# A convolution and pooling mixer layer on eight cores: another tail for the last row blocks, weights contiguous in HBM, the sample's pool products ahead of row block 7's scaling, and the second block's v chunks in two column parts

## The chip, the cores and the metric

One Trainium2 chip, eight cores, one program. Each core takes one of the eight prompt sequences (2048 positions of 1024 channels) and 16 of the 128 sample sequences (4 positions each). The time is device microseconds of the slowest core. No core talks to another.

## The reference

One decoder layer, for the prompt (8 x 2048 x 1024) and for the sample (128 x 4 x 1024), with the same weights:

```python
h = x * rsqrt(mean(x * x) + 1e-6) * norm_g
b, c, u, z_a, v, z_b = split(h @ w_in)            # 1024 -> 6 x 512
cu = c * u
y_a = b * (w0*cu[t-2] + w1*cu[t-1] + w2*cu[t]) * silu(z_a)
pooled = window_mean(v, 2|4|8|16 by group of 128 channels) - v
y_b = (pooled @ pool_w[group]) * pool_scale * silu(z_b)
y = x + concat(y_a, y_b) @ w_out                  # 1024 -> 1024
out = y * rsqrt(mean(y * y) + 1e-6) * final_g
```

The last rows of `cu` and `v` go out as new states; the sample's windows begin with states that come in.

## The kernel before, in words

**Tiling.** The prompt's 2048 rows are 16 row blocks of 128 positions (`gs` 0 to 15); four of them make a block `b` of 512 columns. The sample's 64 rows are `gs` 16, block `S`, and are worked with block 0. Each row block of x is 128 x 1024 in float32 and lives in one of eight tiles `xt`, where it also becomes the output. A row block is squared and summed on ScalarE (`square`, L594), POOL takes the power -0.5 (`rstd`, L987), VectorE scales it by row and gain into bfloat16 (`normalise`, L755), and it is turned over into `hT` (1024 channels on partitions): by TensorE for row blocks 0 to 3 and 16, and by a transposing DMA from SyncE's queue for the others (`flip`, L1114).

**Projections.** For each block TensorE makes 24 chunks of 128 channels x 512 columns: `v` for the groups 3, 2, 1, 0, then `zb` for the same, then `u, c, za, b` for j = 0 to 3 (`project`, L452, eight matmuls each). In block 0 the first chunks are made in parts of 384 and 128 columns (`project_first`, L428), so that they can start before row block 3 is there. Chunks take the four PSUM banks `pP` in turn; ScalarE takes `v`, `zb`, `u` and `za` out of them, VectorE `c` and `b`. From `v` POOL makes the window sums (L1027), VectorE the differences (`pool_diff`, L776), TensorE the group maps (`pool_map`, L462, in the bank `pW`), and VectorE scales them into `mix` (`pool_out`, L795). The convolution is ScalarE's first tap (L686) and VectorE's L816 to L827.

**Outputs.** `project_out` (L506) makes a unit (`gs`, h): 128 rows x 512 columns, eight matmuls; the units take the banks pO0, pO1, pP2 and pP3 in turn. Row block 15 has three units: 512 columns, then twice 256. `residual` (L843) adds a unit to x, ScalarE squares the row block, POOL takes the power, `out_norm` (L873) scales it by `rh` and `fgb` (final_g on all partitions), and SyncE stores it (`store_y`, L1124).

**The order is written out by hand**, one list for each engine; waits are semaphore counts. What matters around the change:

- After block 0, VectorE runs normalise(6), residual(0, 1), normalise(7), residual(1, 1), then four `pool_out` of the sample, then residual(2, 1), out_norm(0) and so on. TensorE runs the other output units of block 0, then the sample's output matmuls (L501), which need these four `pool_out`, then block 1's `v` chunks, each of which needs the flips of row blocks 4 to 7 (L448). SyncE issues flip(7) when normalise(7) is done, and the store of row block 0 next.
- POOL's own DMA queue carries, in this order, x 2 and 3, the first two weight pieces, other weight pieces, `pw`, the pool states, x 4 and 5 between the two halves of `w_out`, x 6 and 7, `fgb` and the sample again. The weights are float32 in HBM, [128, 24576] for `w_in` and [128, 8192] for `w_out`; a piece is a range of columns of these, and the DMA writes it as bfloat16.
- The tail, row block 15: its left 512 columns are squared on ScalarE (L601); POOL takes the root of that sum and writes it into a column beside x (L1093), so that the square of the right 512 columns, that column and the epsilon column (L606) sums the whole row; POOL takes the power (L987). Meanwhile VectorE multiplies the left half by `fgb` (`times_fg_last`, L847) and does out_norm(14); then ScalarE scales the left half (`scale_last`, L613) and stores it from its own queue (L616), while VectorE scales the right half (`out_norm_last`, L854) and SyncE stores that (L1174). SyncE stores 14 ahead of it.

## Time and profile before

| what | us |
|---|---|
| three runs of the program | 258.25, 260.39, 279.44; median 260.39 |
| the profiled execution, its own time | 258.85 |
| its slowest core, span | 257.3 |
| spans of the eight cores | 256.3 to 257.3 |

The span is from the first to the last instruction of a core; the execution's own time is 1.55 us above the slowest span. The page is of core 0. Its slices show TensorE nearly full from 6 to 250 us and the DMA engines nearly full until 84 us. In the rows below, a row begins with its start or its line; "[0.56 <- X]" is idle time of the engine in front of the instruction and what ended it. PE is TensorE, DVE VectorE, ACT ScalarE, POOL GpSimd, and SPq the queue processor of SyncE.

### The profile page before, as it was taken

To read this page: it belongs to the slowest core of one execution; us is meant where nothing else is said; L and a number is where in the kernel's file an instruction comes from. 1 tells how busy PE (TensorE), PEld (TensorE's weight loads), DVE (VectorE), ACT (ScalarE), POOL (GpSimd) and SP (SyncE) were. 2 spreads that over 40 slices of the span, in tenths; PEclk is the share of its full clock that TensorE was granted. 3 is DMA by queue.
4 is the path that set the end of the run, shared out by engine and by line. 5 is a ranking of instruction groups with operands and counts; after the bars stand their busy time and mean duration, and the time that the engine had idled before them with its cause. 6 is when DMAs were issued, how large, how long until landed. Compare 5 with 4: busy or idle time off the path is not lost.

```text
span 257.3 us, 4283 instructions; the slowest of 8 cores (256.3 to 257.3 us)
## 1 busy us (share of the span) xinstructions
PE 244.3 (95%) x1319; PEld 115.7 (45%) x1343; DVE 157.2 (61%) x264; ACT 95.0 (37%) x181; POOL 92.6 (36%) x123
## 2 busy tenths in 40 slices
PE   6889999999999999999999999999999999999990
PEld 2345555555444444444444444444444444444450
DVE  2662227868869564968676327867776106776474
ACT  3635432334336564332134463423133322222142
POOL 5585885026114689000012785000014860000022
PEclk9999999999999999999999999999999999999997
DMA  6999999999998699300135860101034200000034
GB/s 151 230 169 165 167 176 204 167 171 248 184 233 184 161 359 239 68 0 16 26 99 208 260 170 4 41 0 43 4 122 163 86 3 0 0 0 3 0 140 187
DMA packets 22920, 31.19 MB, mean 121 GB/s; under 512 B 15361, under 2 KB 16145, under 8 KB 22386
## 3 DMA queue, kind: packets, MB, share of 16 engines
q0 software_dynamic: 3760, 13.21, 27.0%
q1 hardware_dynamic: 18992, 17.45, 23.9%
q8 instruction: 11, 0.18, 0.3%
q10 hardware_dynamic: 146, 0.27, 0.3%
q14 instruction: 11, 0.09, 0.1%
HBM read 27.05 MB, written 9.24 MB: 141 GB/s over the span
## 4 chain that ended last, share of the span: by engine, by line
PE 69%; DMA 17%; POOL 5%; issue 3%; DVE 2%; ACT 1%; POOLq 0%; DVEq 0%; ACTq 0%
PE pP L452 50%; DMA xt<-xp 17%; PE pO L506 8%; PE pP L506 7%; PE pP L428 3%; POOL s2buf L1027 1%; PE pW L462 1%; PE pO L501 1%; POOL s4buf L1027 1%; ACT junk L594 1%; POOL xt L975 1%; DVE xt L843 1%; POOL s16buf L1027 0%; POOL rx L987 0%; POOLq L119 0%
## 5 line engine op out<-in xcount | busy, mean ns | idle before, releaser
L452 PE MATMUL pP<-hT,w_in_bf 128*128 128x512 bf16 x720 | 163.2, 379 | 1.1
L452 PEld LDWEIGHTS pP<-hT,w_in_bf 128*128 128x128 bf16 x736 | 70.9, 98 | 83.7 <-issue 0.9
L594 ACT ACTIVATE junk<-xt 128x1025 bf16<-128x1025 f32 (+1 forms) x32 | 33.9, 1061 | 52.8 <-DVE xt L843 37.0
L987 POOL TENSOR_TENSOR rh<-ssh,neghalf 128x1 f32<-128x1 f32 x16 | 10.3, 645 | 98.6 <-ACT junk L594 97.6
L805 DVE TENSOR_TENSOR cu_ext<-pP,cu_ext 128x512 f32<-128x512 f32 x16 | 11.1, 692 | 39.2 <-PE pP L452 39.1
L506 PE MATMUL pO<-w_out_bf,mix 128*128 128x512 bf16 (+1 forms) x134 | 30.0, 373 | 0.1
L506 PE MATMUL pP<-w_out_bf,mix 128*128 128x512 bf16 (+1 forms) x125 | 27.8, 372 | 0.2
L686 ACT ACTIVATE A<-cu_ext,consts_sb 128x512 f32<-128x512 f32 x16 | 11.5, 722 | 35.6 <-DVE cu_ext L805 33.2
L755 DVE SCALAR_TENSOR_TENSOR xsb<-xt,rx,gb 128x1024 bf16<-128x1024 f32 (+1 forms) x13 | 18.3, 1405 | 8.4 <-POOL rx L987 8.4
L987 POOL TENSOR_TENSOR rx<-ssx,neghalf 128x1 f32<-128x1 f32 (+1 forms) x17 | 9.8, 577 | 37.8 <-ACT junk L594 37.8
L662 ACT ACTIVATE cu_ext<-pP 128x512 f32<-128x512 f32 x16 | 9.6, 598 | 37.1 <-PE pP L452 28.3
L873 DVE SCALAR_TENSOR_TENSOR xt<-xt,rh,fgb 128x1024 f32<-128x1024 f32 x15 | 20.6, 1377 | 1.9 <-POOL rh L987 1.9
L1027 POOL TENSOR_TENSOR s2buf<-v_ext 128x526 f32<-128x526 f32 (+3 forms) x16 | 18.9, 1183 | 3.0 <-ACT v_ext L641 1.5
L506 PEld LDWEIGHTS pO<-w_out_bf,mix 128*128 128x128 bf16 x136 | 13.2, 98 | 14.7
L1027 POOL TENSOR_TENSOR s4buf<-s2buf 128x524 f32<-128x524 f32 (+5 forms) x15 | 18.4, 1225 | 2.2
L506 PEld LDWEIGHTS pP<-w_out_bf,mix 128*128 128x128 bf16 x128 | 12.5, 98 | 14.5
L843 DVE TENSOR_TENSOR xt<-pO,xt 128x512 f32<-128x512 f32 (+1 forms) x17 | 11.1, 670 | 8.2 <-PE pO L506 8.2
L653 ACT ACTIVATE sbz<-pP 128x512 f32<-128x512 f32 x16 | 9.5, 596 | 13.8 <-PE pP L452 13.6
L843 DVE TENSOR_TENSOR xt<-pP,xt 128x512 f32<-128x512 f32 (+1 forms) x16 | 10.6, 670 | 4.9 <-PE pP L506 4.8
L816 DVE SCALAR_TENSOR_TENSOR A<-cu_ext,consts_sb,A 128x512 f32<-128x512 f32 x16 | 12.9, 806 | 1.1 <-ACT A L686 0.9
L819 DVE SCALAR_TENSOR_TENSOR A<-cu_ext,consts_sb,A 128x512 f32<-128x512 f32 x16 | 12.4, 773 | 1.7
L776 DVE SCALAR_TENSOR_TENSOR pooled<-s16buf,v_ext 128x512 bf16<-128x512 f32 x4 | 2.8, 692 | 15.8 <-POOL s16buf L1027 15.8
(104 smaller groups left out, 199.8 us busy)
## 6 DMA issues: line engine op xcount, KB each, us to landing
yp<-xt SPq DMA_DIRECT2D x15, 512.0 KB, 3.6
xt<-xp SPq DMA_DIRECT2D x10, 512.0 KB, 5.1
xt<-xp POOLq DMA_DIRECT2D x6, 512.0 KB, 26.0
w_in_bf<-w_in POOLq DMA_DIRECT2D x8, 256.0 KB, 11.9
w_in_bf<-w_in POOLq DMA_DIRECT2D x4, 512.0 KB, 18.8
w_in_bf<-w_in POOLq DMA_DIRECT2D x2, 1024.0 KB, 16.3
w_out_bf<-w_out POOLq DMA_DIRECT2D x2, 1024.0 KB, 28.3
fgb<-fg POOLq DMA_DIRECT2D x1, 512.0 KB, 37.0
```

Of the source, the lines that this page charges most:

```text
L452: ins = t.matmul(bank[:, 0:n], lhsT=w_in[:, off + kc * width:off + kc * width + 128], rhs=hT_of(b)[:, kc, 0:n], start=(kc == 0), stop=(kc ...
L506: ins = t.matmul(out_bank(gs, h)[0:m, 0:n], lhsT=mix_of(b)[:, kc, c0:c0 + m], rhs=w_out[:, side, kc, lo:lo + n], start=(i == 0), stop=(i = ...
L594: t.activation(out=junk[0:m, 0:D + 1], in_=with_eps(gs), func=AF.Square, scale=1.0 / ROOT_D, accum_out=dst[0:m, gs:gs + 1]).then_inc(a_sq. ...
L686: t.activation(out=A_of(b, j), in_=cu(b, j, 0, ntok(b)), func=AF.Copy, scale=cw[:, 3 * j:3 * j + 1]).then_inc(a_t1.up((b, j)), 1)
L755: t.scalar_tensor_tensor(out=xsb(gs)[0:m, :], in0=xtile(gs)[0:m, :], scalar=rx[0:m, gs:gs + 1], in1=gb[0:m, :], op0=ALU.mult, op1=ALU.mult ...
L805: t.tensor_tensor(out=cu_new(b, j), in0=bank_of(c), in1=cu_new(b, j), op=ALU.mult).then_inc(d_ch.up(c), 1)
L816: t.scalar_tensor_tensor(out=A, in0=cu(b, j, u, u + n), scalar=cw[:, 3 * j + 1:3 * j + 2], in1=A, op0=ALU.mult, op1=ALU.add).then_inc(d_ow ...
L819: t.scalar_tensor_tensor(out=A, in0=cu(b, j, 2 * u, 2 * u + n), scalar=cw[:, 3 * j + 2:3 * j + 3], in1=A, op0=ALU.mult, op1=ALU.add).then_ ...
L843: t.tensor_tensor(out=x, in0=out_bank(gs, h)[0:m, 0:cs.stop - cs.start], in1=x, op=ALU.add).then_inc(d_th.up((gs, h)), 1)
L873: t.scalar_tensor_tensor(out=xtile(gs)[0:m, :], in0=xtile(gs)[0:m, :], scalar=rh[0:m, gs:gs + 1], in1=fgb[0:m, :], op0=ALU.mult, op1=ALU.m ...
L987: t.tensor_tensor(out=dst[0:m, gs:gs + 1], in0=src[0:m, gs:gs + 1], in1=neghalf[0:m, :], op=ALU.pow).then_inc(done.up(gs), 1)
L1027: ins = t.tensor_tensor(out=wsb[ww][:, lo:hi], in0=in0, in1=in1, op=ALU.add)
```

## The change

Four things:

1. **VectorE's order after block 0**: the four `pool_out` of the sample come before normalise(7) instead of after residual(1, 1).
2. **Block 1's v chunks**: `project_first` becomes `project_part(b, i, lo, hi)`; block 1 makes the first 384 columns of its v chunks 3, 2, 1, then their last 128 columns, then chunk 0 whole. A part waits for the flips of its own columns only.
3. **Weights**: in HBM each piece of `w_in` and each half of `w_out` is one contiguous run, rows of a partition one behind the other. The host lays them out so.
4. **The tail**: unit (15, 1) is now the columns 768 to 1023 and (15, 2) the columns 512 to 767. ScalarE squares the left half, then columns 768 to 1023 with the epsilon column; VectorE adds the two sums, squares 512 to 767 itself and adds that (`square_middle`); POOL takes the power of this sum (`root_last`). The root of the left sum is gone. Row block 14 is multiplied by `fgb` on POOL (`times_fg(14)`, into the sample's old x tile, ahead of POOL's rstd for 14) and scaled on ScalarE (`scale_14`, ahead of `scale_last`), and SyncE stores it after row block 15's right half.

```diff
-    win_d = din("w_in", [128, W_TOT]).ap()
+    win_d = din("w_in", [128 * W_TOT]).ap()
...
-    wout_d = din("w_out", [128, NKC * D]).ap()
+    wout_d = din("w_out", [2, 128, NKC * 512]).ap()
...
-                return slice(256 + 256 * h, 512 + 256 * h)
+                return slice(1024 - 256 * h, 1280 - 256 * h)
...
-            def project_first(i, lo, hi):
-
-                c = (0, "v", i)
-                bank = pP[PLACE[c]]
+            def project_part(b, i, lo, hi):
+
+                c = (b, "v", i)
+                bank = pP[PLACE[c] % 4]
                 if PLACE[c] < 2:
                     pe.wait_ge(d_g.sem, d_g.n(PLACE[c]))
-                for gs in range(lo // 128, hi // 128):
-                    evacuated(gs)
+                if b > 0:
+                    was = CHUNKS[PLACE[c] - 4]
+                    pe.wait_ge(evac(was).sem, evac(was).n(was))
+                    if i < 2:
+                        pe.wait_ge(d_th.sem, d_th.n(last_in_bank(b - 1, 1 - i)))
+                for gs in range(4 * b + lo // 128, 4 * b + hi // 128):
+                    if b == 0:
+                        evacuated(gs)
+                    else:
+                        pe.wait_ge(*flipped(gs))
                 piece, off, width = W_TABLE[COLS["v"] + 128 * i]
                 pe.wait_ge(m_w[piece], 16)
                 for kc in range(NKC):
                     ins = t.matmul(bank[:, lo:hi], lhsT=w_in[:, off + kc * width:off + kc * width + 128],
-                                   rhs=hT[0][:, kc, lo:hi], start=(kc == 0), stop=(kc == NKC - 1))
+                                   rhs=hT[b % 2][:, kc, lo:hi], start=(kc == 0), stop=(kc == NKC - 1))
                 if hi == 512:
                     ins.then_inc(pe_ch.up(c), 1)
...
-                for g in GS_DOWN:
-                    project(b, "v", g)
+                if b == 1:
+                    for lo, hi in ((0, 384), (384, 512)):
+                        for g in (3, 2, 1):
+                            project_part(b, g, lo, hi)
+                    project(b, "v", 0)
+                else:
+                    for g in GS_DOWN:
+                        project(b, "v", g)
...
-                act.wait_ge(a_sq.sem, a_sq.n(("h half", 15)) - 1)
-                t.activation(out=junk[:, 0:512], in_=xt[7][:, 0:512], func=AF.Square,
-                             accum_out=ssh[:, 17:18]).then_inc(a_sq.up(("h half", 15)), 1)
-                act.wait_ge(d_th.sem, d_th.n((15, 2)))
-                act.wait_ge(p_half.sem, p_half.n(15))
-                act.wait_ge(a_sq.sem, a_sq.n(("h", 15)) - 1)
-                t.activation(out=junk[:, 0:514], in_=xt_all[:, 7, 512:D + 2], func=AF.Square, scale=1.0 / ROOT_D,
-                             accum_out=ssh[:, 15:16]).then_inc(a_sq.up(("h", 15)), 1)
+                act.wait_ge(a_sq.sem, a_sq.n(("h left", 15)) - 1)
+                t.activation(out=junk[:, 0:512], in_=xt[7][:, 0:512], func=AF.Square, scale=1.0 / ROOT_D,
+                             accum_out=ssh[:, 17:18]).then_inc(a_sq.up(("h left", 15)), 1)
+                act.wait_ge(d_th.sem, d_th.n((15, 1)))
+                act.wait_ge(a_sq.sem, a_sq.n(("h end", 15)) - 1)
+                t.activation(out=junk[:, 0:257], in_=xt_all[:, 7, 768:D + 1], func=AF.Square, scale=1.0 / ROOT_D,
+                             accum_out=ssh[:, 15:16]).then_inc(a_sq.up(("h end", 15)), 1)
+
+            def scale_14():
+
+                act.wait_ge(p_fg.sem, p_fg.n(14))
+                act.wait_ge(p_rh.sem, p_rh.n(14))
+                t.activation(out=xt[6][:, :], in_=xt_s[:, :], func=AF.Copy, scale=rh[:, 14:15]).then_inc(a_y.up(14), 1)
...
             square_last()
+            scale_14()
             scale_last()
...
+            def square_middle():
+
+                dve.wait_ge(a_sq.sem, a_sq.n(("h end", 15)))
+                t.tensor_tensor(out=ss_end[:, 0:1], in0=ssh[:, 15:16], in1=ssh[:, 17:18],
+                                op=ALU.add).then_inc(d_ss.up("left"), 1)
+                dve.wait_ge(d_th.sem, d_th.n((15, 2)))
+                t.scalar_tensor_tensor(out=wsb[4][:, 0:256], in0=xt[7][:, 512:768], scalar=1.0 / D,
+                                       in1=xt[7][:, 512:768], op0=ALU.mult, op1=ALU.mult,
+                                       accum_out=ss_end[:, 1:2]).then_inc(d_ss.up("middle"), 1)
+                dve.wait_ge(d_ss.sem, d_ss.n("middle"))
+                t.tensor_tensor(out=ss_end[:, 2:3], in0=ss_end[:, 0:1], in1=ss_end[:, 1:2],
+                                op=ALU.add).then_inc(d_ss.up("all"), 1)
...
             residual(0, 1)
+            for g in GS_DOWN:
+                pool_out(S, g, pW[:, g * 64:(g + 1) * 64], (S, "all"))
             normalise(7)
             residual(1, 1)
-            for g in GS_DOWN:
-                pool_out(S, g, pW[:, g * 64:(g + 1) * 64], (S, "all"))
             residual(2, 1)
...
+            square_middle()
             dve.wait_ge(d_th.sem, d_th.n((15, 0)))
             times_fg_last()
-            out_norm(14)
             out_norm_last()
...
-                t.dma_start(out=w_in[:, lo:hi], in_=win_d[:, lo:hi]).then_inc(m_w[k], 16)
+                t.dma_start(out=w_in[:, lo:hi],
+                            in_=win_d[128 * lo:128 * hi].rearrange("(p c) -> p c", p=128)).then_inc(m_w[k], 16)
...
-                            in_=wout_d[:, h * NKC * 512:(h + 1) * NKC * 512]).then_inc(m_wo[h], 16)
+                            in_=wout_d[h]).then_inc(m_wo[h], 16)
...
+            def times_fg(gs):
+
+                pool.wait_ge(m_fg, 16)
+                pool.wait_ge(d_xs.sem, d_xs.n(16))
+                pool.wait_ge(a_sq.sem, a_sq.n(("x", 16)))
+                pool.wait_ge(d_th.sem, d_th.n((gs, 1)))
+                t.tensor_tensor(out=xt_s[:, :], in0=xt[gs % NXS][:, :], in1=fgb[:, :],
+                                op=ALU.mult).then_inc(p_fg.up(gs), 1)
+
+            def root_last():
+
+                pool.wait_ge(d_ss.sem, d_ss.n("all"))
+                t.tensor_tensor(out=rh[:, 15:16], in0=ss_end[:, 2:3], in1=neghalf[:, :],
+                                op=ALU.pow).then_inc(p_rh.up(15), 1)
...
                 for s in range(4 if b < 3 else 3):
+                    if (b, s) == (3, 2):
+                        times_fg(14)
                     rstd("h", 4 * b + s)
-            pool.wait_ge(a_sq.sem, a_sq.n(("h half", 15)))
-            t.tensor_tensor(out=xt_all[:, 7, D + 1:D + 2], in0=ssh[:, 17:18], in1=half[:],
-                            op=ALU.pow).then_inc(p_half.up(15), 1)
-            rstd("h", 15)
+            root_last()
...
-                sp.wait_ge(d_ty.sem, d_ty.n(gs))
+                if gs == 14:
+                    sp.wait_ge(a_y.sem, a_y.n(gs))
+                else:
+                    sp.wait_ge(d_ty.sem, d_ty.n(gs))
...
-            for gs in range(12, 15):
+            for gs in range(12, 14):
                 store_y(gs)
             sp.wait_ge(d_ty.sem, d_ty.n((15, 1)))
             t.dma_start(out=yp[15 * 128:16 * 128, 512:D], in_=xt[7][:, 512:D]).then_inc(m_y[7], 16)
+            store_y(14)
...
-        for (c0, n) in subs:
-            outs.append(w[:, c0:c0 + n].reshape(NKC, 128, n).transpose(1, 0, 2).reshape(128, NKC * n))
-    return np.ascontiguousarray(np.concatenate(outs, axis=1))
+        rows = [w[:, c0:c0 + n].reshape(NKC, 128, n).transpose(1, 0, 2).reshape(128, NKC * n) for (c0, n) in subs]
+        outs.append(np.concatenate(rows, axis=1).reshape(-1))
+    return np.ascontiguousarray(np.concatenate(outs))
```

## Rows read from the trace of the kernel before

**Rows 1.** Part 1 of the page: busy time, share of the span, instructions, core 0.

```profile
PE 244.3 (95%) x1319; PEld 115.7 (45%) x1343; DVE 157.2 (61%) x264; ACT 95.0 (37%) x181; POOL 92.6 (36%) x123
```

**Rows 2.** Timeline, core 0, 75 to 84 us: start us, us, instruction, idle before.

```profile
77.62 1.28 DVE L755 SCALAR_TENSOR_TENSOR xsb<-xt,rx,gb 128x1024 bf16<-128x1024 f32 x1 [0.37 <-POOL rx L987]
...
79.42 0.85 DVE L795 SCALAR_TENSOR_TENSOR mix_s<-pW,consts_sb,sbz_s 128x64 bf16<-128x64 f32 x4
...
79.95 1.92 PE L501 MATMUL pO<-w_out_bf,mix_s 128*64 128x512 bf16 x16 [0.56 <-DVE mix_s L795]
```

**Rows 3.** The view of all cores: span, mean granted clock; core 6.

```profile
core 6: 257.2 us, clock 0.995
```

**Rows 4.** TensorE's waits on core 6: us in total, times, longest.

```profile
PE pP L452 <- DMA w_in_bf<-w_in: 0.5, 1, 0.5
```

**Rows 5.** SyncE's timeline, core 0: the issue of flip(7).

```profile
78.98 1.23 SPq L1114 DMA_TRANSPOSE hT<-xsb  x1
```

**Rows 6.** Instructions of the tile hT: its DMAs from issue to landing.

```profile
DMA to landing us min/median/max: 2.7/2.8/9.6
```

**Rows 7.** Groups of TensorE by line and shape, core 0: busy us, mean ns.

```profile
L452 PE MATMUL pP<-hT,w_in_bf 128*128 128x512 bf16 x720 | 163.2, 379 | 1.1
...
L428 PE MATMUL pP<-hT,w_in_bf 128*128 128x384 bf16 x24 | 4.2, 326 | 0.3 <-DVE hT L769 0.3
...
L428 PE MATMUL pP<-hT,w_in_bf 128*128 128x128 bf16 x24 | 1.5, 219 | 0.0
```

**Rows 8.** Timeline of core 0: the square of x row block 7.

```profile
75.61 1.06 ACT L594 ACTIVATE junk<-xt 128x1025 bf16<-128x1025 f32 x1 [1.05 <-DMA xt<-xp]
```

**Rows 9.** Timeline, core 0, from 247 us: start us, us, instruction, idle before.

```profile
247.73 1.27 DVE L873 SCALAR_TENSOR_TENSOR xt<-xt,rh,fgb 128x1024 f32<-128x1024 f32 x1
...
249.25 0.55 POOL L987 TENSOR_TENSOR rh<-ssh,neghalf 128x1 f32<-128x1 f32 x1 [2.90 <-ACT junk L594]
...
249.75 0.63 ACT L601 ACTIVATE junk<-xt 128x512 bf16<-128x512 f32 x1 [0.64 <-DVE xt L843]
...
250.59 0.42 DVE L843 TENSOR_TENSOR xt<-pO,xt 128x256 f32<-128x256 f32 x1 [0.45 <-PE pO L506]
...
250.93 0.68 DVE L847 TENSOR_TENSOR s8buf<-xt,fgb 128x512 f32<-128x512 f32 x1
251.31 0.63 ACT L606 ACTIVATE junk<-xt 128x514 bf16<-128x514 f32 x1 [0.84 <-POOL xt L1093]
251.53 1.28 DVE L873 SCALAR_TENSOR_TENSOR xt<-xt,rh,fgb 128x1024 f32<-128x1024 f32 x1
...
252.18 1.04 POOL L987 TENSOR_TENSOR rh<-ssh,neghalf 128x1 f32<-128x1 f32 x1 [1.01 <-ACT junk L606]
253.31 0.72 ACT L613 ACTIVATE xt<-s8buf,rh 128x512 f32<-128x512 f32 x1 [1.27 <-POOL rh L987]
253.39 0.75 DVE L854 SCALAR_TENSOR_TENSOR xt<-xt,rh,fgb 128x512 f32<-128x512 f32 x1 [0.58 <-POOL rh L987]
```

**Rows 10.** Timeline of POOL, core 0: one addition of 520 columns.

```profile
26.10 1.06 POOL L1027 TENSOR_TENSOR s8buf<-s4buf 128x520 f32<-128x520 f32 x1
```

**Rows 11.** SyncE's timeline, core 0: the issue of row block 14's store.

```profile
252.88 0.33 SPq L1124 DMA_DIRECT2D yp<-xt  x1
```

**Rows 12.** Windows, core 0: us, busy us of five engines, PEclk, DMA share, GB/s.

```profile
253.00:254.00 1.00, 0.00 (x0) 0.00 (x0) 0.61 (x1) 0.69 (x1) 0.22 (x1) 1.00 0.30 123
254.00:255.00 1.00, 0.00 (x0) 0.00 (x0) 0.14 (x1) 0.03 (x1) 0.00 (x0) 0.58 1.00 401
255.00:256.00 1.00, 0.00 (x0) 0.00 (x0) 0.00 (x0) 0.00 (x0) 0.00 (x0) 0.50 0.96 367
256.00:257.30 1.30, 0.00 (x0) 0.00 (x0) 0.00 (x0) 0.00 (x0) 0.00 (x0) 0.50 0.33 121
```

More of the change, by code:

```diff
@@ L140, in build_program @@
         neghalf = sb("neghalf", [128, 1])
-        half = sb("half", [128, 1])
+        ss_end = sb("ss_end", [128, 3])
         ones = sb("ones_row", [1, 128])
@@ L263, in build_program @@
         SQ += [("x", gs) for gs in range(8, 12)] + [("h", gs) for gs in range(4, 8)]
-        SQ += [("x", gs) for gs in range(12, 16)] + [("h", gs) for gs in range(8, 15)] + [("h half", 15), ("h", 15)]
+        SQ += [("x", gs) for gs in range(12, 16)] + [("h", gs) for gs in range(8, 15)] + [("h left", 15), ("h end", 15)]
         pe_g = Count(sem("pe_g"), range(2))
@@ L289, in build_program @@
         d_th = Count(sem("d_th"), ALL_UNITS)
-        d_ty = Count(sem("d_ty"), OUTS[:-1] + [(15, 1)])
+        d_ty = Count(sem("d_ty"), OUTS[:-2] + [(15, 1)])
         d_fg = Count(sem("d_fg"), [15])
-        a_y = Count(sem("a_y"), [15])
+        d_ss = Count(sem("d_ss"), ["left", "middle", "all"])
+        a_y = Count(sem("a_y"), [14, 15])
         d_own = Steps(sem("d_own"))
-        p_id = Count(sem("p_id"), ["neghalf", "half", "ones", "bf"])
+        p_id = Count(sem("p_id"), ["neghalf", "ones", "bf"])
         p_rx = Count(sem("p_rx"), SUBS)
@@ L298, in build_program @@
         p_rh = Count(sem("p_rh"), OUTS)
-        p_half = Count(sem("p_half"), [15])
+        p_fg = Count(sem("p_fg"), [14])
         p_own = Steps(sem("p_own"))
@@ L532, in _ @@
             keep_busy(2)
-            project_first(3, 0, 384)
-            project_first(2, 0, 384)
+            project_part(0, 3, 0, 384)
+            project_part(0, 2, 0, 384)
             first_transposes(3)
-            project_first(1, 0, 384)
+            project_part(0, 1, 0, 384)
             for g in (3, 2, 1):
-                project_first(g, 384, 512)
-            project_first(0, 0, 512)
+                project_part(0, g, 384, 512)
+            project_part(0, 0, 0, 512)
             project(0, "zb", 3)
@@ L848, in times_fg_last @@
                                 op=ALU.mult).then_inc(d_fg.up(15), 1)
+            def square_middle():
[9 more added lines that the diff above has]
+                                op=ALU.add).then_inc(d_ss.up("all"), 1)
             def out_norm_last():
                 dve.wait_ge(p_rh.sem, p_rh.n(15))
-                dve.wait_ge(a_sq.sem, a_sq.n(("h", 15)))
                 t.scalar_tensor_tensor(out=xt[7][:, 512:D], in0=xt[7][:, 512:D], scalar=rh[:, 15:16], in1=fgb[:, 512:D],
@@ L1030, in _ @@
             t.memset(neghalf[:], -0.5).then_inc(p_id.up("neghalf"), 1)
-            t.memset(half[:], 0.5).then_inc(p_id.up("half"), 1)
             t.memset(ones[:], 1.0).then_inc(p_id.up("ones"), 1)
@@ L1040, in _ @@
                             pattern=[[-1, 128]], channel_multiplier=1).then_inc(p_id.up("bf"), 1)
-            pool.wait_ge(p_id.sem, p_id.n("half"))
+            pool.wait_ge(p_id.sem, p_id.n("neghalf"))
             w_piece(2)
@@ L1200 @@
     w_in2 = _piece_major(np.asarray(w_in, f)[0], W_PIECES)
-    w_out2 = _piece_major(np.asarray(w_out, f)[0], [[(0, 512)], [(512, 512)]])
+    w_out2 = _piece_major(np.asarray(w_out, f)[0], [[(0, 512)], [(512, 512)]]).reshape(2, 128, NKC * 512)
     ng = np.ascontiguousarray(np.asarray(norm_g, f)[0].reshape(1, D))
```

## The prediction

> **What bounds the kernel now.** I read the page first, then the cores, TensorE's waits, the timeline around 79 us, and the last ten microseconds as a timeline and in 1 us windows. TensorE is busy 244.3 us [rows 1] of core 0's span of 257.3 us. The other 13 us lie at three places: some before the first projection, 0.56 us before the sample's output matmuls [rows 2], and the rest after the last matmul. So a change can gain only where TensorE waits, at the start, at 79 us and at the end, and it loses wherever it adds matmul time. The program's time is that of the slowest core, and the cores don't wait at the same places: core 6 has a span of 257.2 us [rows 3] with no wait before the sample's output, but with 0.5 us on a weight piece [rows 4] that core 0 doesn't have.
>
> **Part 1, the sample's four pool products ahead of normalise(7).** Now DVE runs normalise(7) at 77.62 for 1.28 us, a residual, then the four pool_out at 79.42, and TensorE's sample output starts at 79.95 after 0.56 us of idle time named after them [rows 2]. Moved ahead, the four start when DVE is free, in the 0.37 us gap before normalise(7) at about 77.3, and end at about 78.15, before TensorE has finished the matmuls in front (79.39 = 79.95 - 0.56). The 0.56 us goes on core 0, on a core like 6 nothing goes. What becomes late is normalise(7): 0.85 us of products less the 0.37 us gap, so about 0.5 us. Behind it on SP is flip(7), now issued at 78.98 [rows 5], then at 79.5; a transposing DMA lands a median of 2.8 us after its issue [rows 6], so at 82.3. Its issue takes 1.23 us, to 80.7; SP's next instruction, the store of row block 0, needs out_norm(0), which DVE comes to only after normalise(7) and two residuals, so it isn't late. The first v chunks would wait for this flip at 81.3, up to 1.0 us; that is what part 2 covers.
>
> **Part 2, v chunks 3, 2, 1 of block 1 in 384 and 128 columns.** The 384-column parts need flips 4 to 6 only. Block 0 has these shapes: 24 matmuls of 384 columns cost 4.2 us, 24 of 128 cost 1.5 us, and 720 of 512 cost 163.2 us, or 5.44 for 24 [rows 7]. 4.2 + 1.5 - 5.44 = +0.26 us. That is the price on every core; below, 0.1 us (part of the 4.2 us is the start of two separate groups), above, 0.4. The 384-column parts cover TensorE from 81.3 to 85.3, so flip(7) has 3 us to spare and is hidden. If this cover were gone, the price would be the 1.0 us above. Chunk 3 is complete at 85.8 instead of 83.75, so ACT's take_v and POOL's window sums start later, at most by 2 us; their product is the first pool map, which stands behind eight whole chunks of 1.8 us (163.2 / 720 * 8), so I cost this at nothing. Bank waits of chunk 1 (its residual must be over) fall 2.6 us after the start of chunk 3's first part and are hidden by it.
>
> Parts 1 and 2: core 0 -0.56 + 0.26 = -0.30 us, core 6 +0.26 us.
>
> **Part 3, contiguous weights.** The same bytes, with the same rows per partition in SBUF, come from one run of HBM instead of rows with a pitch. The trace of before doesn't show such a layout for the weights. What it can give is what TensorE waits for weights: 0.5 us on core 6 [rows 4], nothing on core 0, and the earlier landing of x row block 7, whose square starts at 75.61 as soon as it lands [rows 8] and whose effect on TensorE part 1 has already taken away. What it can cost, if the runs were slower, is again x 7 late (a rival below). Between -0.5 and 0 for core 6 I take -0.25, the middle; for core 0 nothing. So the slowest core stands at about 257.3 - 0.3 = 257.0 (core 0) or 257.2 + 0.26 - 0.25 = 257.2 (core 6): -0.1 us for the program, with bounds -0.3 and +0.2, before the tail.
>
> The page "DMA: Bandwidth & Descriptors" of the Trainium skill, section "Latency and other measured facts", says that loads whose partitions lie at a large power of two apart in HBM run at down to half the rate, and that laying tiles out contiguously is a cure. By that the weights would come sooner and the waits on weights would go altogether: core 6 would gain its whole 0.5 us and the sum would be 0.1 us lower.
>
> **Part 4, the tail.** All times are core 0's [rows 9], with TensorE's own shift left out.
> The old path: squares of the left half from 249.75, a pow on it, the square of 514 columns from 251.31, the last pow from 252.18, out_norm_last from 253.39 to 254.14. The last pow takes 1.04 us, where the pow at 249.25 takes 0.55. The row that lies over the slow one is out_norm(14) on DVE, 251.53 to 252.81, with both its tensors in SBUF; the pow ends 0.41 us after it. Over the fast one lie residuals that read PSUM. So a pow that begins under such a DVE instruction ends about 0.4 us after that one.
> The new path: ACT's left square is where it was, over at about 250.5. The right quarter (257 columns) starts at 250.7. 514 columns take 0.87 us from their start to the start of the pow that waits for them (251.31 to 252.18); ACT's 512 or 514 columns and the column count say about 0.2 us less for half of them: 0.65, so DVE's first add is at 251.35. DVE's scaled product costs 1.28 us at 1024 columns and 0.75 at 512: 1.04 ns a column and 0.22 fixed. Hence two adds on one column at 0.22 each, a square of the middle quarter at 0.48, and some 0.1 between dependent instructions: 0.22 + 0.1 + 0.48 + 0.1 + 0.22 = 1.12, so the sum is there at 252.45. That is 0.3 us later than the 252.18 of now: the removed pow and its waits are paid for by three DVE instructions in a row. Then times_fg_last (0.68) starts on DVE at once, 252.5 to 253.2, again with both inputs in SBUF, and the last pow is again under it: it ends at 253.2 + 0.4 = 253.6, out_norm_last runs 253.75 to 254.5, scale_last (0.72) 253.7 to 254.4. So the engines end 0.35 us later. Bounds: if the pow wins against times_fg_last and takes 0.55, 0.5 us earlier than this (-0.15 against now); if POOL's work for 14 stands in the way, 0.6 later (+0.95).
> That work: times_fg(14) on POOL, 1024 columns. POOL adds 520 columns in 1.06 us [rows 10]; twice that is 2.1. It may start at 247.9, but out_norm(13) is on DVE until 249.0 with both inputs in SBUF; then 249.0 to 251.1, then rstd(14) 0.55 to 251.65. This one ends right over DVE's first add, the place where 0.3 us more can be lost. scale_14 on ACT, 1024 columns, is twice 0.72 at most: 251.7 to 253.1. It is ahead of scale_last on ACT, and 0.6 us short of being in its way.
>
> The page "SBUF — State Buffer" of the Trainium skill, section "Who interferes with whom", says that a VectorE instruction with two SBUF inputs and a GpSimd instruction that reads SBUF exclude each other for a whole instruction, whoever comes first. The trace agrees in the 1.04 against 0.55 us of the pow. By the rule, times_fg(14) on POOL would also stop DVE's first add until 251.1 or 251.65, and the sum would be 0.3 us higher than mine.
>
> **The stores decide the end.** Row block 14 is now stored from 252.88 [rows 11], 1.3 us before block 15's halves. The four windows from 253 us on hold 123, 401, 367 and (for 1.3 us) 121 GB/s [rows 12]: 0.123 + 0.401 + 0.367 + 0.157 = 1.05 MB, which is blocks 14 and 15 exactly, and nothing else. At some 385 GB/s the transfers are full from 253.7 to 256.4, and the span ends 0.9 us later. So the end is set by when the first of these three stores can start, and by 2.7 us of transfer. Now that is block 14, free early. After the change SP waits for block 15's right half first, and store_y(14) stands behind it. The first bytes come 0.8 us after an issue (252.88 to 253.7): scale_last's own store is issued at 254.45, bytes from 255.2; the right half's is at 254.6 and block 14's at 254.95, both within the transfer of the first. 255.2 + 2.7 + 0.9 = 258.8 against 257.3: +1.5 us. Though scale_14 has block 14 ready at 253.1, it isn't sent. With the bounds of the engines (0.5 less, 0.6 more) and 0.2 us for the issue: +0.8 to +2.2.
>
> **Sum.** -0.1 + 1.5 = +1.4 on the profiled execution's 258.85 us, so 260.2 us. The median of the three runs shown is 260.39, 1.5 above that execution, and their lowest is 258.25; so the sum lies inside the scatter of the runs. A difference under 2%, 5.2 us, is about what a measurement of this kernel can't tell from no change.
>
> **Rivals.**
> (a) The tail gets shorter as rebuilt. For it: one of two pows, each with its waits, is gone, and out_norm(14) has left DVE. The pow is unblocked and DVE's small instructions cost less than 0.2; the engines end 0.6 earlier, and block 15 is in flight at 253.9. If block 14's bytes then cost only what they exceed in the transfer, the end is 0.5 earlier: 258.85 - 0.1 - 0.5 = 258.2. Against it: the saturated windows, which have no room for 512 KB sent later.
> (b) Faster loads shift everything: x and weights land earlier on all cores, the wait for weights (0.5) and half a microsecond of the start go. 260.2 - 0.9 = 259.3. For it: TensorE's 0.5 us on core 6; against: x 0 to 2 are ahead of the weights and core 0 waits for no weight.
> (c) Slower, the other side: contiguous pieces read slower. x 7 stands in POOL's queue behind all weights and lands at 75.6 after 74 us of transfers. flip(7) has 3 us to spare, so from 4% slower loads on TensorE waits. At 12% x 7 lands at 84.5, 9 us later, and 6 us show: 266 us. For it only that nothing of the trace excludes it; against it, that the x row blocks have this layout already, in the same queue.
> (d) A gain of over 2% would need 5.2 us, more than all waits at the start and at 79 us together; I see no mechanism.
>
> **Chances.** Forecast (258.9 to 261.5) 0.63; (a) 0.19; (b) 0.11; (c) 0.04, nearly all over 2%; the rest 0.03, mostly scatter. Faster by over 2%: 0.02; within 2%: 0.94; slower: 0.04. The range takes (a) and (b) and 0.5 us above the forecast's own: 257.8 to 262.0.
>
> **What would show it.** TensorE's idle time before L501 gone on core 0; the 384- and 128-column rows at about 5.7 us for 24 and no wait at the 128-column parts; flip(7) issued near 79.5. At the end: the sum's last add not before 252.3 minus TensorE's shift, the last pow near 1 us under times_fg_last, block 14 issued last on SP, after the right half, and windows at 385 GB/s for 2.7 us that start at about 255 instead of 253.7. Wrong would be: a last pow of 0.55 us; transfers that end less than 0.5 us later than now; a TensorE wait on a flip or on weights; or a span that differs by more than 3 us.

## The result and the profile after

The changed kernel takes 261.06 us (median of 22 runs, 259.21 to 262.19), the kernel before 260.29 (22 runs, 258.18 up); the ratio is 1.006, interval 1.0039 to 1.008. So it is slower, by 1.0 to 2.1 us as the interval has it: less than the 2%, but the interval leaves out 1. The two medians are only 0.8 us apart. Apart from two slow ones of the kernel before (279.44 and 306.26 us), which the ratio leaves out, most runs lie in two groups, before 258.2 to 258.7 and 260.2 to 260.7 us, after 259.2 to 259.5 and 260.9 to 262.2 us, and group against group the medians differ by 0.9 to 1.0 us. The profiled execution took 260.56 us; it is shown on core 0 unless another is named.

The tail first, as it answers to [rows 9]. The timeline of core 0 from 247 us; the columns are start, us, instruction, idle time before.

```profile
247.50 1.28 DVE L906 SCALAR_TENSOR_TENSOR xt<-xt,rh,fgb 128x1024 f32<-128x1024 f32 x1
247.72 3.27 POOL L1040 TENSOR_TENSOR xt<-xt,fgb 128x1024 f32<-128x1024 f32 x1 [1.61 <-DVE xt L864]
...
249.52 0.63 ACT L616 ACTIVATE junk<-xt 128x512 bf16<-128x512 f32 x1 [0.64 <-DVE xt L864]
...
250.34 0.42 ACT L620 ACTIVATE junk<-xt 128x257 bf16<-128x257 f32 x1
250.36 0.42 DVE L864 TENSOR_TENSOR xt<-pO,xt 128x256 f32<-128x256 f32 x1 [0.45 <-PE pO L515]
...
250.95 0.20 DVE L874 TENSOR_TENSOR ss_end<-ssh 128x1 f32<-128x1 f32 x1 [0.16 <-ACT junk L620]
250.96 0.54 POOL L1021 TENSOR_TENSOR rh<-ssh,neghalf 128x1 f32<-128x1 f32 x1
251.07 0.41 DVE L877 SCALAR_TENSOR_TENSOR s4buf<-xt 128x256 f32<-128x256 f32 x1
...
251.59 1.15 ACT L627 ACTIVATE xt<-xt,rh 128x1024 f32<-128x1024 f32 x1 [0.74 <-POOL rh L1021]
251.60 0.16 DVE L881 TENSOR_TENSOR ss_end<-ss_end 128x1 f32<-128x1 f32 x1
251.68 0.68 DVE L868 TENSOR_TENSOR s8buf<-xt,fgb 128x512 f32<-128x512 f32 x1
251.90 0.87 POOL L1046 TENSOR_TENSOR rh<-ss_end,neghalf 128x1 f32<-128x1 f32 x1 [0.41 <-DVE ss_end L881]
252.86 0.72 ACT L633 ACTIVATE xt<-s8buf,rh 128x512 f32<-128x512 f32 x1
252.87 0.75 DVE L887 SCALAR_TENSOR_TENSOR xt<-xt,rh,fgb 128x512 f32<-128x512 f32 x1 [0.51 <-POOL rh L1046]
```

The last residual starts at 250.36, where it started at 250.59; the two instructions that scale the halves start 2.5 us after it, where VectorE's was at 2.8 (253.39 - 250.59). So the engines' part got 0.3 us shorter. times_fg(14) on POOL takes 3.27 us, the first 1.0 us of it under out_norm(13). The last pow starts at 251.90 under times_fg_last (251.68 to 252.36) and ends 0.41 us after that, as the pow of before did.

The issues of the last stores, ScalarE's (ACTq) and SyncE's, and the windows, which answer to [rows 11] and [rows 12]:

```profile
253.66 0.41 ACTq L636 DMA_DIRECT2D yp<-xt  x1
253.70 0.33 SPq L1224 DMA_DIRECT2D yp<-xt  x1
254.12 0.39 SPq L1174 DMA_DIRECT2D yp<-xt  x1
```

```profile
253.00:254.00 1.00, 0.00 (x0) 0.00 (x0) 0.62 (x1) 0.58 (x1) 0.00 (x0) 0.83 0.00 0
254.00:255.00 1.00, 0.00 (x0) 0.00 (x0) 0.00 (x0) 0.00 (x0) 0.00 (x0) 0.50 0.46 176
255.00:256.00 1.00, 0.00 (x0) 0.00 (x0) 0.00 (x0) 0.00 (x0) 0.00 (x0) 0.50 1.05 397
256.00:257.00 1.00, 0.00 (x0) 0.00 (x0) 0.00 (x0) 0.00 (x0) 0.00 (x0) 0.50 1.00 406
257.00:258.10 1.10, 0.00 (x0) 0.00 (x0) 0.00 (x0) 0.00 (x0) 0.00 (x0) 0.50 0.17 63
```

Nothing moves before 254.5; then come 0.176 + 0.397 + 0.406 + 0.069 = 1.05 MB, again blocks 14 and 15. The first of the three stores is now issued at 253.66 (ScalarE's), 3.3 us after the last residual; it was 2.3 (252.88 - 250.59). Row block 14's, ready at 252.74 (scale_14, 251.59 + 1.15), is issued last, at 254.12.

I call **tail** the time on one core from the start of the last residual to the end of its span. Before: 6.7 to 7.2 us, mean of the cores 6.93. After: 7.7 to 8.0, mean 7.83. The **body** is the time from the first 384-column matmul to the last residual: before 234.3 to 235.3, mean 234.75; after 234.2 to 234.8, mean 234.31. A core's span is its start, the body and the tail. On the mean over the cores the body gave 0.4 us back and the tail took 0.9. TensorE's timeline of core 0, in answer to [rows 2]:

```profile
79.80 1.92 PE L510 MATMUL pO<-w_out_bf,mix_s 128*64 128x512 bf16 x16
81.65 5.41 PE L437 MATMUL pP<-hT,w_in_bf 128*128 128x384 bf16 x48
86.90 3.40 PE L461 MATMUL pP<-hT,w_in_bf 128*128 128x512 bf16 x15
```

No idle time stands before L510, the sample's output, and none before the parts. The 48 matmuls of the parts last from 81.65 to 86.90. But this pair of profiles doesn't show that the order did it. On core 0 x row block 7 was squared at 74.20 here, 58.0 us after the core's first 384-column matmul (16.20), and at 75.61 before, 60.1 us after it (15.50); the other seven cores of before, where it was squared 59.2 to 59.8 us after it, had no such wait in the old order either. normalise(7) starts at 76.30 here, 1.3 us before the 77.62 of before and not 0.5 after it, so flip(7) had no delay to hide in this execution. Group 3 below tests the order.

The rest of the body's gain lies elsewhere. The two other long bodies of before are those of cores 3 and 7 (235.3 and 235.2 us), and there TensorE waits for weight pieces among block 0's first parts, 1.3 and 1.6 us in all, a part of it before the body begins; core 7:

```profile
19.03 4.53 PE L428 MATMUL pP<-hT,w_in_bf 128*128 128x384 bf16 x40 [0.93 <-DMA w_in_bf<-w_in]
```

The slowest core of this execution is core 2 with 259.0 us, and its first 384-column matmul started at 16.83 where other cores' was at 14.3 to 16.2. The start differs between the cores of one execution, by 1.5 us in the profile of before (14.6 to 16.1) and by 2.5 us in this one; part of a single difference is this.

### The profile page after: what moved, and what is told of

Its sections match the earlier page's. It is cut to its first block, busy times and chain, and to the rows that moved or that the text cites. A ratio compares the mean times of both kernels' runs of the same rounds, so it can differ in the third digit from the quotient of the medians.

```text
span 259.0 us, 4336 instructions; the slowest of 8 cores (256.4 to 259.0 us)
## 1 busy us (share of the span) xinstructions
PE 244.4 (94%) x1343; PEld 117.2 (45%) x1367; DVE 157.5 (61%) x267; ACT 96.0 (37%) x182; POOL 95.3 (37%) x122
## 4 chain that ended last, share of the span: by engine, by line
PE 90%; issue 2%; DVE 2%; DMA 2%; ACT 1%; POOL 0%; POOLq 0%; DVEq 0%; ACTq 0%
PE pP L461 61%; PE pO L515 11%; PE pP L515 9%; PE pP L437 5%; DMA xt<-xp 2%; PE pW L471 1%; PE pO L510 1%; PE pP L388 1%; DVE xsb L784 1%; ACT junk L609 1%; PE pO L399 0%; POOL rx L1021 0%; DVE xt L906 0%; POOLq L119 0%; DVE xt L864 0%
## 5 line engine op out<-in xcount | busy, mean ns | idle before, releaser
L461 PE MATMUL pP<-hT,w_in_bf 128*128 128x512 bf16 x695 | 157.9, 379 | 0.9
L461 PEld LDWEIGHTS pP<-hT,w_in_bf 128*128 128x128 bf16 x712 | 68.7, 98 | 80.1
L1021 POOL TENSOR_TENSOR rh<-ssh,neghalf 128x1 f32<-128x1 f32 x15 | 9.6, 643 | 94.4 <-ACT junk L609 94.4
L906 DVE SCALAR_TENSOR_TENSOR xt<-xt,rh,fgb 128x1024 f32<-128x1024 f32 x14 | 19.3, 1385 | 1.9 <-POOL rh L1021 1.9
L1076 POOL TENSOR_TENSOR s4buf<-s2buf 128x524 f32<-128x524 f32 (+5 forms) x15 | 17.8, 1189 | 2.1
L673 ACT ACTIVATE sbz<-pP 128x512 f32<-128x512 f32 x16 | 9.5, 597 | 14.6 <-PE pP L461 14.3
## 6 DMA issues: line engine op xcount, KB each, us to landing
w_in_bf<-w_in POOLq DMA_DIRECT2D x2, 1024.0 KB, 16.2
```

The source lines that it names most:

```text
L461: ins = t.matmul(bank[:, 0:n], lhsT=w_in[:, off + kc * width:off + kc * width + 128], rhs=hT_of(b)[:, kc, 0:n], start=(kc == 0), stop=(kc ...
L906: t.scalar_tensor_tensor(out=xtile(gs)[0:m, :], in0=xtile(gs)[0:m, :], scalar=rh[0:m, gs:gs + 1], in1=fgb[0:m, :], op0=ALU.mult, op1=ALU.m ...
L1021: t.tensor_tensor(out=dst[0:m, gs:gs + 1], in0=src[0:m, gs:gs + 1], in1=neghalf[0:m, :], op=ALU.pow).then_inc(done.up(gs), 1)
L1076: ins = t.tensor_tensor(out=wsb[ww][:, lo:hi], in0=in0, in1=in1, op=ALU.add)
```

## The experiments

Each group of four ran on one chip, beside the kernel before on the same chip; the groups are on three chips. "Ratio" is to that kernel.

**Group 1: which part costs.** The stores' order first:

```diff
-            for gs in range(12, 14):
+            for gs in range(12, 15):
                 store_y(gs)
             sp.wait_ge(d_ty.sem, d_ty.n((15, 1)))
             t.dma_start(out=yp[15 * 128:16 * 128, 512:D], in_=xt[7][:, 512:D]).then_inc(m_y[7], 16)
-            store_y(14)
```

> The changed kernel with row block 14 stored ahead of row block 15's right half. Tail means, on one core, from the start of the last residual (the 256 columns of unit (15, 2)) to the end of the span: core 0 6.7 us before (250.59 to 257.3), 7.7 us after (250.36 to 258.1). Theory (the stores set the end): block 14 is ready at 252.74 and is issued at once, 1.3 us before it now is; 1.05 MB then flows from about 0.8 us after that, and the tail falls to 6.7 us on every core, 1.0 less than after. Rival (the engines' end sets it: out_norm_last and scale_last as late as they are): the tail stays at 7.5 or more. Time against the kernel before: 0.4 us faster to 0.2 slower by the theory, 1 us slower by the rival.

Ratio 0.9941 (0.9916 to 0.9967), so 1.5 us faster than the kernel before; tails 6.8 to 7.05, mean 6.94, 0.9 us under the changed kernel's. The last residual, SyncE's issues and the windows of its core 0:

```profile
249.75 0.42 DVE L864 TENSOR_TENSOR xt<-pO,xt 128x256 f32<-128x256 f32 x1 [0.45 <-PE pO L515]
...
252.19 0.33 SPq L1174 DMA_DIRECT2D yp<-xt  x1
253.08 0.33 SPq L1224 DMA_DIRECT2D yp<-xt  x1
```

```profile
252.00:253.00 1.00, 0.00 (x0) 0.00 (x0) 0.75 (x1) 0.84 (x2) 0.15 (x1) 0.50 0.00 0
253.00:254.00 1.00, 0.00 (x0) 0.00 (x0) 0.01 (x1) 0.00 (x0) 0.00 (x0) 0.50 0.98 389
254.00:255.00 1.00, 0.00 (x0) 0.00 (x0) 0.00 (x0) 0.00 (x0) 0.00 (x0) 0.50 0.97 385
255.00:256.00 1.00, 0.00 (x0) 0.00 (x0) 0.00 (x0) 0.00 (x0) 0.00 (x0) 0.50 0.78 275
```

The first store goes out 2.4 us after the last residual (252.19 - 249.75) instead of 3.3, the same 1.05 MB flows from 253.0 on without a gap, and all ends 0.9 us earlier against the residual. The theory stands. The tail is now as long as that of the kernel before (6.93); the 1.5 us are the body's, below. The changed kernel itself was not run on this chip: with 0.9 us more tail than this run it would be some 0.6 us faster than the kernel before here, an estimate from these two numbers.

The changed kernel with `store_y(14)` taken out (row block 14 of the prompt's output is left out, and its semaphore is waited for once instead of twice):

> The changed kernel with row block 14 of the prompt's output not stored at all (its 128 rows are left out of the output). Theory: 0.52 MB less at 385 GB/s is 1.35 us less transfer behind the same engines, so the tail (last residual's start to the span's end) falls from 7.7 to about 6.4 us. Rival, the end hangs on the last issue and a fixed landing time: the tail falls by the 0.4 us between two issues only, to 7.3.

```profile
254.00:255.00 1.00, 0.00 (x0) 0.00 (x0) 0.00 (x0) 0.00 (x0) 0.00 (x0) 1.00 0.45 174
255.00:256.00 1.00, 0.00 (x0) 0.00 (x0) 0.00 (x0) 0.00 (x0) 0.00 (x0) 0.58 0.93 350
256.00:257.00 1.00, 0.00 (x0) 0.00 (x0) 0.00 (x0) 0.00 (x0) 0.00 (x0) 0.50 0.00 0
```

0.52 MB, and over at 256; tails 6.4 to 6.6, mean 6.51, 1.3 us under the changed kernel's, the 1.35 of the theory. The bytes count, not the issue.

Parts 1 to 3 with the old tail, and the new tail alone (the diff's tail hunks undone, and all the others undone):

> Parts 1 to 3 of the change (order, column parts, contiguous weights) with the tail of the kernel before. Theory: the tail is 6.7 us as before and TensorE ends 0.0 to 0.5 us earlier than before on the mean over cores, so the time is 0 to 0.7 us below the kernel before. Rival (the loss sits in parts 1 to 3, for instance weights that hold up the first x row blocks): this kernel is as slow as the changed one, 0.6% over the kernel before.

> The kernel before with the new tail alone. Theory: tail 7.7 us on every core against 6.7, TensorE's work as before, so 1.0 us (0.4%) slower than the kernel before, between 0.7 and 1.3. Rival (loss in parts 1 to 3): no slower than before within 0.2%.

The old tail with parts 1 to 3: ratio 0.9946 (0.9928 to 0.9965), mean tail 6.87. The new tail alone: ratio 1.004 (1.0019 to 1.0061), mean tail 7.85. So the tail loses 1.0 us, and on this chip parts 1 to 3 gain 1.4, twice what the theory allowed. The body of the run with the new tail alone, which has the old order, says where: it is 234.9 to 236.3 us, mean 235.7, and with the old tail and the new order 234.2 to 235.6, mean 234.5. TensorE's waits on cores 2 and 7 with the old order:

```profile
PE pO L510 <- DVE mix_s L810: 1.1, 1, 1.1
```

```profile
PE pO L510 <- DVE mix_s L810: 1.3, 1, 1.3
```

This is the wait of [rows 2], twice as long. x row block 7 was squared at 76.63 and 76.43 us there, where [rows 8] has 75.61. The eight cores have it for 0.3 to 1.3 us, 0.7 on the mean, and with the new order no core of this chip had it. That is 0.7 of the 1.2 us between the two mean bodies; the rest is not taken apart, and as the contiguous weights were not run alone on this chip, no run excludes that they have a share in it. Waits for weights are there on both sides, up to 1.2 us on a core with the old layout and 0.8 with the new. Group 2 takes the parts apart, group 3 the cause.

**Group 2: the parts.** Contiguous weights alone:

> The kernel before with contiguous weights alone. Before, TensorE waits for weights (L452 or L428 on a DMA, or L506 on w_out) on some cores for 0.4 to 1.6 us, and for the sample's products 0.5 to 1.3 us, the more the later x row block 7 lands (75.5 to 76.6 us in the run with the new tail alone). Theory (loads matter little): these waits shrink by 0 to 0.5 us, x 7 lands up to 1 us earlier, the time is 0 to 0.5 us below the kernel before. Rival (the loads are what parts 1 to 3 gained): x 7 lands over 1 us earlier, the wait before the sample's output falls under 0.2 us on all cores and the time is 1.0 us or more below. The third, slower loads: x 7 later than before.

Ratio 1.0001 (0.9989 to 1.0013). The POOL queue's packets took 26.4% of 16 engines' span, and in the three other kernels of this group, with the old layout, 26.3, 26.5 and 26.4%. Nor do the waits for weights go: TensorE has them for 0.4, 2.1 and 1.0 us on cores 0, 1 and 7, where the kernel before had 1.3, 0.5 and 1.6 us on its cores 3, 6 and 7. The longest, on core 1:

```profile
19.04 4.53 PE L428 MATMUL pP<-hT,w_in_bf 128*128 128x384 bf16 x40 [1.54 <-DMA w_in_bf<-w_in]
```

The layout does nothing here.

Order and parts; order alone; parts alone:

```diff
             residual(0, 1)
+            for g in GS_DOWN:
+                pool_out(S, g, pW[:, g * 64:(g + 1) * 64], (S, "all"))
             normalise(7)
             residual(1, 1)
-            for g in GS_DOWN:
-                pool_out(S, g, pW[:, g * 64:(g + 1) * 64], (S, "all"))
```

```diff
-                for g in GS_DOWN:
-                    project(b, "v", g)
+                if b == 1:
+                    for lo, hi in ((0, 384), (384, 512)):
+                        for g in (3, 2, 1):
+                            project_part(b, g, lo, hi)
+                    project(b, "v", 0)
...
```

> The kernel before with the sample's products moved ahead and the v chunks in parts, weights as before. Theory: the wait before the sample's output (0.5 to 1.3 us on the cores of the last runs) is gone on every core, 24 more matmuls cost 0.26 us, no wait on a flip, so 0.3 to 1.0 us (0.1 to 0.4%) below the kernel before; weight waits stay as they were. Rival (all is in the loads): the same as before within 0.2 us.

> The kernel before with the sample's four products ahead of normalise(7) and the v chunks whole. Theory (the prediction's part 1): the wait before the sample's output goes, and a wait on flip(7) comes in before block 1's first v chunk: about 1.0 us where x 7 is as early as in the profile of before, more where it lands later. So 0.0 to 0.8 us slower than the order with the parts. Rival: flip(7) lands in time, no wait, and this is 0.26 us faster than with the parts.

> The kernel before with block 1's v chunks in parts and the old order of VectorE. Theory: nothing waits for flip(7) at that place, so the parts only cost: 24 matmuls of 384 and 24 of 128 columns run 0.1 to 0.4 us longer than 24 of 512, the wait before the sample's output stays at 0.5 us or more, and the time is 0.1 to 0.4 us above the kernel before, less than its interval can tell. Rival: on cores where x 7 lands late the first v chunk already waits for flip(7) in the kernel before, and the parts gain 0.3 us or more there.

Order and parts: 0.9999 (0.9988 to 1.001). Order alone: 1.0007 (0.9994 to 1.0021). Parts alone: 1.0034 (1.0018 to 1.005). On this chip there was nothing to gain: x 7 was squared at 73 to 75 us on most cores, and the gain of 0.3 to 1.0 us that was expected of order and parts did not come. The flip's wait is real but smaller than I had worked out, 0.5 us on one core and 0.2 on another:

```profile
PE pP L452 <- DMA hT<-xsb: 0.5, 1, 0.5
```

The body of a core on which TensorE never waits is 234.10 us with whole chunks (five cores with the contiguous layout alone) and 234.16 with parts (four cores with parts and order): the parts cost 0.06 us. The 0.3% of the parts alone, 0.9 us of the slowest core, is more than that, and more than the 0.1 to 0.4 us expected; the mean span of the cores grew by 0.2 us only (256.85 against 256.61). Its profile has waits of 0.3 to 0.4 us on three cores for ScalarE to empty a bank of a v chunk, but single cores of other kernels have these too; what makes the parts without the order slower stays open.

**Group 3: does x 7 decide?** The kernel before with `fgb` loaded ahead of x 7, in the old order, then with order and parts:

```diff
             load_x(6)
-            load_x(7)
             t.dma_start(out=fgb[:], in_=fg_d).then_inc(m_fg, 16)
+            load_x(7)
```

> The kernel before with fgb loaded ahead of x row block 7 instead of behind it in POOL's queue: 0.5 MB at some 220 GB/s, so x 7 lands about 2.4 us later (76 to 78 us). Theory (the wait before the sample's output is set by x 7 and is what order and parts take away): the wait grows by as much, from 0 to 0.6 us to some 2 to 3 us, and the time is 1.5 to 2.5 us (0.6 to 1.0%) above the kernel before. Rival (there is slack behind the loads): under 0.5 us above.

> The same late x 7 with the sample's products moved ahead and the v chunks in parts (weights and tail as before). Theory: the products don't wait for x 7, flip(7) is issued at about 81.4 and lands at 84.2, before the 384-column parts end at 85.3: no wait, time within 0.5 us of the kernel before, 1.5 to 2.5 us below the kernel with late x 7 and the old order. Rival (the order merely shifts the wait to the flip): a wait on the transposing DMA of 1 us or more at the 128-column parts, and no more than 1 us below.

Old order: ratio 1.0035 (1.0019 to 1.005), 0.9 us slower. New order: 0.9999 (0.9984 to 1.0014); 1.3 us between the two medians. The dose was half of what I meant: x 7 was squared at 75.2 to 77.1 us with the old order and at 74.4 to 76.8 with the new. The latest of it on either side, core 5 with the old order and core 6 with the new, ScalarE's square and TensorE's output matmuls of the sample:

```profile
77.14 1.06 ACT L594 ACTIVATE junk<-xt 128x1025 bf16<-128x1025 f32 x1 [3.31 <-DMA xt<-xp]
...
81.48 1.92 PE L501 MATMUL pO<-w_out_bf,mix_s 128*64 128x512 bf16 x16 [1.91 <-DVE mix_s L795]
```

```profile
76.80 1.06 ACT L608 ACTIVATE junk<-xt 128x1025 bf16<-128x1025 f32 x1 [1.66 <-DMA xt<-xp]
...
79.56 1.92 PE L509 MATMUL pO<-w_out_bf,mix_s 128*64 128x512 bf16 x16
```

With x 7 at 77.14 and the old order TensorE idles 1.91 us; with it at 76.80 and the new order it doesn't. All eight cores of the old order wait, from 0.3 to 1.9 us; with the new order no core waits there or on a flip. What counts is x 7 against the core's own progress: the squares lie 59.9 to 61.7 us after the core's first 384-column matmul with the old order, and 60.8 us after it on core 6 with the new, as late as on cores 4 and 6 with the old order (60.9), which wait 1.6 us. So order and parts are an insurance: they pay when x 7 is late.

The last pow, and the changed kernel itself again:

```diff
-            square_middle()
             dve.wait_ge(d_th.sem, d_th.n((15, 0)))
             times_fg_last()
+            square_middle()
```

> The changed kernel with times_fg_last ahead of square_middle on VectorE. Theory (the last pow takes 0.87 instead of 0.55 us because times_fg_last, with two SBUF inputs, lies over it): the pow takes 0.55 us now; the sum comes 0.4 us later because VectorE is busy until about 0.7 us after the last residual; the engines end 0.1 us later or the same, and the tail stays at 7.8 to 8.0 us. Rival (the 0.3 us is the instruction's own): the pow stays at 0.87 and the tail grows by 0.4.

```profile
250.15 0.42 DVE L864 TENSOR_TENSOR xt<-pO,xt 128x256 f32<-128x256 f32 x1 [0.45 <-PE pO L515]
...
250.49 0.84 DVE L868 TENSOR_TENSOR s8buf<-xt,fgb 128x512 f32<-128x512 f32 x1
250.73 1.00 POOL L1021 TENSOR_TENSOR rh<-ssh,neghalf 128x1 f32<-128x1 f32 x1
...
252.15 0.55 POOL L1046 TENSOR_TENSOR rh<-ss_end,neghalf 128x1 f32<-128x1 f32 x1 [0.42 <-DVE ss_end L881]
252.80 0.75 DVE L887 SCALAR_TENSOR_TENSOR xt<-xt,rh,fgb 128x512 f32<-128x512 f32 x1 [0.80 <-POOL rh L1046]
```

The last pow has nothing over it and takes 0.55 us; instead rstd(14), which now lies under times_fg_last, takes 1.00 and times_fg_last 0.84. Ratio 1.004 (1.0023 to 1.0057), mean tail 8.08, 0.25 us more than the changed kernel's: a bit over the 8.0 that I gave. So the last pow was long because of the instruction over it, and nothing is gained by moving it.

> The changed kernel itself again, on one chip with the others of this call. Theory: the sum of the parts measured apart, tail +0.9 to +1.0 us, weights 0, order and parts 0 to -1.3 by how late x 7 lands in the kernel before on this chip: 0.1 us faster to 1.0 slower than before here. Rival (the whole is worse than its parts): 1.5 us or more slower.

Ratio 1.0039 (1.0021 to 1.0058): 1.0 us slower, mean tail 7.82, body 234.16 on six of eight cores. On this chip it is the sum of its parts: 0.9 us of tail, and nothing from the rest.

## Why the prediction was right or wrong

**The level was the step that failed, and with it the direction.** The forecast was a difference of +1.4 us on one execution's 258.85, and it stood as 260.2 beside a median of 260.39: read against the median it says no change or slightly faster, and the kernel became slower by 1.0 to 2.1 us. Most runs of the kernel before lie between 258.2 and 260.7, and the profiled execution lay near the lower end. The sum should have been put on the median as well: 260.3 + 1.4 = 261.7. The 1.4 us itself was too much, against 0.8 us between the medians and 0.9 to 1.0 within a group of runs. That the profiled execution took 260.56 us, close to the forecast's 260.2, is luck: its slowest core started late (16.83), and over the cores tail and body add up to +0.9 - 0.4 = +0.5 us.

**The stores decide the end: right, and the largest term.** The mechanism was as forecast, a full 1.05 MB from the first store's issue on, with block 14 last. Its size was +1.5 us and it measured +0.9 to +1.0. The missing half microsecond is in the engines' sum, which I had at 0.35 us later and which came 0.3 earlier. From the last residual's start to the last pow's start the sum said 1.9 us and the trace has 1.54 (251.90 - 250.36): the first add came 0.59 us after that residual's start (250.95) and not 0.76 (251.35 - 250.59), the two adds cost 0.20 and 0.16 instead of 0.22 each, the square 0.41 instead of 0.48, and after its first add VectorE went on at once instead of after 0.1. times_fg_last started 1.3 us after the residual (251.68) and not 1.9, so the pow, which ended 0.41 us behind it, was over sooner too.

**The last pow under times_fg_last: right.** 0.87 us, over 0.41 us after it; without it 0.55. The rule on the page "SBUF — State Buffer" of the Trainium skill (section "Who interferes with whom"), that two such instructions exclude each other, agrees, also for times_fg(14), which began under out_norm(13) and took 3.27 us, 1.2 more than the 2.1 of its work. The 0.3 us that it would have added by holding back VectorE's first add did not show: that add ran at 250.95, as times_fg(14) ended (250.99), beside a pow of 0.54. Under this pow, which had come first, VectorE's square of the middle quarter ran too (251.07 to 251.48, both inputs in SBUF), and neither was longer: 0.41 us, and 0.54 against the 0.55 of a pow alone. So the lengthening showed where VectorE's instruction had begun first.

**Part 1: right in mechanism, and sized from one execution.** The 0.56 us was one core's; the wait is 0 to 1.9 us, by how late x 7 lands. I took the profile's core 0 and subtracted its wait, and as other cores had none I forecast -0.1 us for parts 1 to 3; it is 0 on one chip and -1.4 on another. The step that failed here is that the size was read from one landing of x 7. **The column parts: mis-sized.** +0.26 us was a difference of busy times, and these overlap: the parts are busy for 5.41 us from 81.65, to 87.06, and the next chunk starts at 86.90. The body grew by 0.06. The cover of flip(7) held, also with x 7 at 76.8; without the parts the price was at most 0.5 us and not 1.0, with x 7 early.

**Part 3: the gain of 0.25 us on core 6 was wrong.** Alone it is nothing. The prediction also left out that cores 3 and 7 of before wait for weights, for 1.3 and 1.6 us, more than core 6 does. The changed kernel too has TensorE waiting for weights, 0.3 us on core 1 and 0.9 on core 3, which the prediction had named as a sign of being wrong. The rates in "DMA: Bandwidth & Descriptors" of the Trainium skill (section "Latency and other measured facts") are for row pitches from 512 KiB (207 GB/s) to 8 MiB (103 GB/s); the pitches here are 96 KiB (24576 columns of 4 bytes) and 32 KiB. The runs don't agree with the gain that I drew from it, and the measurement decides.

**The rivals.** (a) had the engines right (0.3 us sooner, not 0.6) and the end wrong: the windows are full, as said against it. (b) and (c) fell with the layout's zero, measured on one chip.

The changed kernel with block 14 stored first (0.9941) and the one with parts 1 to 3 and the old tail (0.9946) beat the kernel before on their chip by the same amount. The changed kernel is 0.4 to 0.6% slower than the kernel before wherever it ran; it was not run on their chip, but its tail is 0.9 us longer than either's. Where x 7 comes early the two should be level with the kernel before, as order and parts alone were (0.9999); neither was run there.

## What to carry to other kernels

At the end of a kernel count the bytes that are still to be stored and when the first of them can leave: if the transfer is full from then on, the end moves with the first bytes. Here a ready store moved to the back let them leave 0.9 us later and made the tail 0.9 us longer. A forecast of a difference belongs on the median of the runs, not on the profiled execution alone. A wait that hangs on the landing of a load has a spread, so read it on all cores, and in more than one execution, before it is priced.

## What the runs showed of the hardware

In the run with times_fg_last first, VectorE's product took 0.84 instead of 0.68 us and POOL's pow, which began under it, 1.00 instead of 0.55. POOL's times_fg(14) still ran over the product's first 0.3 us (247.51 + 3.27 = 250.78), so these rows don't say which of the two POOL instructions held the product up. And the same kernel before was at 260.4 us on one chip and 258.9 and 258.7 on two others, and in the profiles of the kernels run beside it x row block 7 was squared at 75.5 to 76.6 us on the first (the new tail alone) and at 73.5 to 74.9 on the second (the order alone). The granted clock doesn't explain the first chip's time: 243 of the 248 records of a core in its 31 runs of the kernel before show 0.990 or more. It does go with the two groups of runs of the changed kernel in the result: in all 15 runs of 260.9 us and more, two or four cores show 0.978 to 0.984, and in the seven others no core is under 0.986.
